# Spreading the w_out projection and the second norm of three sequence slabs over the attention pipeline of a two-layer transformer kernel

## The chip, the cores and the metric

The kernel runs on all 8 cores of one Trainium2 chip. The batch has 8 sequences, each core computes one of them through both layers, and the cores exchange nothing. The metric is the time of one execution on the device in microseconds, taken from the slowest core, as the median of several runs.

## What is computed

One sequence has 2048 positions of width 1024. The reference runs two layers; each is

```
h = rms_norm(x, norm1_w);  proj = h @ w_in            # 1024 -> 2564
ya = gated MLP mixer;  yb = SSD (state space) mixer;  yc = pooling mixer
yd = differential attention, 4 heads, causal, ALiBi bias:
     p0, p1 = two softmaxes per head;  o = (p0 - lam * p1) @ v;  rms_norm(o)
x = x + concat(ya, yb, yc, yd) @ w_out                # 1024 -> 1024
h = rms_norm(x, norm2_w)
x = x + (silu(h @ w_gate) * (h @ w_up)) @ w_down      # 1024 -> 2816 -> 1024
```

The change touches how the last mixer (differential attention), the product with `w_out` and the second norm are ordered in each of the two layers. What is computed stays the same.

## The kernel before, in words

Activations stay in SBUF with the feature dimension on partitions: `xT` (float32 residual), `hT` (normed input, bf16) and `mixT` (output of the mixers, bf16), each as 8 chunks of 128 features by 2048 positions. Work on them goes by four slabs of 512 positions. The kernel is written as one Python program that appends every instruction to the list of its engine in the order of the code and works out the semaphore waits from the regions that instructions read and write (in PSUM by whole banks). So each engine runs its instructions in exactly the order of the code, and an instruction that waits holds up all that is behind it on its engine. There is no scheduler.

The names of engines in rows: PE is TensorE (PEld its weight loads), ACT ScalarE, DVE VectorE, POOL GpSimd.

**Attention** (lines 840 to 944). The queries are cut into 8 super-blocks of 256 positions (`qs`). For each of them and each of 4 heads a loop runs over the key blocks of 128 that the causal mask and a cut-off of the ALiBi bias leave: 263 steps in a layer. A step is a score matmul (`emit_S`, 512 columns, since both softmax halves lie side by side; a second matmul adds the mask on the diagonal), an exponential of the score bank on ScalarE, and a value matmul (`emit_exp_pv`) that accumulates the head's output. Scores go in turn through three PSUM banks, `Sbanks`. The pipeline is three deep: the code emits the score matmul of step k+2, then the exponential and the value matmul of step k (`retire`). So the bank that step k has used is next written by the score matmul of step k+3.

Three steps behind the last step of a head its output is turned by eight small transposes (line 883, called T here). Behind the fourth head `epilogue_a` normalizes both halves of the super-block on VectorE and GpSimd, and six steps later `epilogue_b` transposes each half (line 906) and ScalarE copies it into `mixT`. So the attention part of a slab (two super-blocks) is complete nine steps into the next super-block.

**w_out and norm 2** (lines 950 to 961). Once attention is over, 32 units run, for each of 4 slabs 8 output chunks. A unit is 8 matmuls of 512 columns into one of six PSUM banks and one VectorE addition onto `xT`. The norm of a slab (`norm_slab`, line 452) is 8 squares on ScalarE, each followed by a matmul with ones that sums over partitions, then Ln and Exp on ScalarE (the inverse root), then 8 multiplications on VectorE into `hT`. The norm of slab s-1 stands behind the units of slab s, the last two norms stand together.

**FFN** (lines 966 on). Weights come in six groups of up to 4 column blocks through GpSimd's DMA queue into ring slots of the arena. The first group's gate and up weights go into ring slots 0 and 1, where the two halves of `w_out` lie until their last matmul; the slots behind hold the attention's tensors before. The first FFN step needs the gate weights for its first 8 matmuls, the up weights for the next 8, and `hT` of slab 0.

Of the kernel before, what the change touches and what calls it, by code (L numbers as in the profile page):

```python
# [11 lines left out]
AF = mybir.ActivationFunctionType  # L12
ALU = mybir.AluOpType
# [229 lines left out]
D = 1024  # L243
L = 2048
NT = 16
NS = 4
# [3 lines left out]
EPS = 1e-6  # L250
# [5 lines left out]
CP_N1W, CP_N2W, CP_CONVW, CP_CONVB, CP_DCOL, CP_SSMNW, CP_PSCALE, CP_QNW, CP_KNW, CP_BS = 0, 8, 16, 40, 46, 48, 50, 52, 53, 54  # L256
# [60 lines left out]
def build(nlayers=2, dbg=(), stop=None):  # L317
# [29 lines left out]
    P = Prog(nc, sem)  # L347

    xT = sb("xT", [128, 8, L], F32)
    hT = sb("hT", [128, 8, L], BF16)  # L350
    mixT = sb("mixT", [128, 8, L], BF16)
# [67 lines left out]
    def psbank(lo=0, hi=6):  # L419
        k = (lo, hi)  # L420
        v = psrot.get(k, 0)
        psrot[k] = v + 1
        return lo + v % (hi - lo)
# [25 lines left out]
        rs = bm.alloc([128, 512], F32)  # L449
        return sq, ms, rs  # L450

    def norm_slab(s, nw_off, bufs):
        sq, ms, rs = bufs
        sl = slice(s * 512, (s + 1) * 512)
        b = psbank()
        for c in range(8):
            P.act(sq[c % 2], xT[:, c, sl], AF.Square)
            P.mm(psA[:, b, :], onesb[:], sq[c % 2], start=(c == 0), stop=(c == 7))
        P.act(ms, psA[:, b, :], AF.Ln, scale=1.0 / D, bias=EPS)
        P.act(rs, ms, AF.Exp, scale=-0.5)  # L460
        for c in range(8):
            P.stt(hT[:, c, sl], xT[:, c, sl], colp[:, nw_off + c:nw_off + c + 1], rs, ALU.mult, ALU.mult)
# [28 lines left out]
    def layer(li, pre_normed=False):  # L491
# [409 lines left out]
        def epilogue_b(qb):  # L901
            ql = slice(qb * 128, (qb + 1) * 128)
            j = qb % 2
            ts0 = j * 2
            for jj in range(2):
                P.transpose(pst[:, ts0 + jj, :], onbs[j][:, jj * 128:(jj + 1) * 128], identb[:])
            P.copy('act', mixT[:, 6:8, ql], pst[:, ts0:ts0 + 2, :])

        pend = []
        deferred = []  # L910

        def fire(item):
            _, kind, args = item
            if kind == 'T':
                qs_, h_ = args
                emit_oT_transposes(qs_, h_)
                if h_ == 3:
                    epilogue_a(2 * qs_)
                    epilogue_a(2 * qs_ + 1)
                    deferred.append([6, 'E', 2 * qs_])  # L920
                    deferred.append([6, 'E', 2 * qs_ + 1])
            else:
                epilogue_b(args)

        def retire():
            pu, pb = pend.pop(0)
            emit_exp_pv(pu, pb)
            for d in deferred:
                d[0] -= 1
            ready = [d for d in deferred if d[0] <= 0]  # L930
            for d in ready:
                deferred.remove(d)
                fire(d)
            if pu[4]:
                deferred.append([3, 'T', (pu[0], pu[1])])

        for u in units:
            pend.append((u, emit_S(u)))
# [3 lines left out]
            retire()  # L942
        while deferred:
            fire(deferred.pop(0))

        if stop != 'D':
            dump('mix%d' % li, mixT)
# [1 line left out]

        nb = norm_bufs()  # L950
        for s in range(NS):
            sl = slice(s * 512, (s + 1) * 512)
            for c in range(8):
                half, cj = c // 4, c % 4
                b = psbank()
                for mc in range(8):
                    P.mm(psA[:, b, :], pO[half][:, mc, cj * 128:(cj + 1) * 128], mixT[:, mc, sl], start=(mc == 0), stop=(mc == 7))
                P.tt('dve', xT[:, c, sl], xT[:, c, sl], psA[:, b, :], ALU.add)
            if s >= 1:
                norm_slab(s - 1, CP_N2W, nb)  # L960
        norm_slab(NS - 1, CP_N2W, nb)

        dump('x1_%d' % li, xT)
        chk('wout')
# [174 lines left out]
```

How the kernel before makes its waits and increments, by code:

```python
        def run(engname, e):  # L157
            for waits, thunk, tok in plan[engname]:
                if thunk is None:
                    for s, v in waits:
                        e.wait_ge(semh[s], v)
                    continue
                for s, v in waits[:-1]:
                    e.wait_ge(semh[s], v)
                ins = thunk(e)
                if waits:
                    s, v = waits[-1]
                    ins._wait_ge(semh[s], v)
                if tok is None:
                    pass
                elif tok[0].startswith('d_'):
                    ins.then_inc(semh[tok[0]], 16)
                else:
                    ins.then_inc(semh[tok[0]], 1)
```

## Time and profile before

| | |
|---|---|
| median of 3 runs | 2691.66 us (2691.56 to 2691.91) |
| the profiled execution | 2690.67 us, the span of its slowest core 2688.8 us |
| spans of the 8 cores | 2682.9 to 2688.8 us |
| TensorE busy | 2143.3 us (80% of the span) |
| VectorE, ScalarE, GpSimd busy | 989.1, 873.7, 285.5 us |
| attention, first layer | 510.5 to 794.8 us |
| w_out and norm 2, first layer | 808.5 to 885.5 us |

The rows further down are from one profiled execution of the slowest core. All times in them are microseconds from the start of its span. A matmul of 512 columns is shown with its modelled duration, which is longer than its distance to the next one, so for a row of matmuls the distance between starts is what counts. The granted clock is a share of 2.4 GHz; 0.50 is 1.2 GHz.

### The profile page before, as it was taken

How to read it: one execution, taken by the hardware profiler on the slowest of the kernel's cores; microseconds unless marked ns; L12 is line 12 of the kernel's file. 1: busy time of each engine (PE TensorE's matmuls, PEld its weight loads, DVE VectorE, ACT ScalarE, POOL GpSimd, SP SyncE). 2: the span in 40 equal slices, each digit the busy share in tenths (PEclk: the TensorE clock that was granted, in tenths of full speed). 3: DMA queues.
4: the chain of work that ended last, by engine and by line, in shares of the span. 5: the costliest groups of instructions: out<-in, count | busy, mean ns of one | idle time of the engine just before them, and what ended most of it. 6: DMA issues, size and time to landing. Idle time of an engine off the chain costs nothing.

```text
span 2688.8 us, 26256 instructions; the slowest of 8 cores (2682.9 to 2688.8 us)
## 1 busy us (share of the span) xinstructions
PE 2143.3 (80%) x9828; PEld 940.5 (35%) x9828; DVE 989.1 (37%) x1912; ACT 873.7 (32%) x1512; POOL 285.5 (11%) x428
## 2 busy tenths in 40 slices
PE   4546755877879999999965486478778799999997
PEld 3212343433324344444312234343323334444443
DVE  2542065322114433334465403642221344333445
ACT  3322344446761211111142234354567231111111
POOL 0340032011000000000015102301110000000000
PEclk7677976878889999999977698696888899999999
DMA  6011010200000633211200201011000062213103
GB/s 152 10 17 16 1 24 0 32 0 1 1 0 11 90 48 43 36 18 23 26 0 1 32 0 24 1 16 16 1 1 0 1 94 32 38 25 48 24 1 125
DMA packets 56655, 69.19 MB, mean 26 GB/s; under 512 B 5456, under 2 KB 46416, under 8 KB 56528
## 3 DMA queue, kind: packets, MB, share of 16 engines
q0 software_dynamic: 51200, 49.63, 13.4%
q1 hardware_dynamic: 5328, 17.88, 2.0%
q8 instruction: 77, 1.26, 0.2%
q14 instruction: 50, 0.41, 0.1%
HBM read 108.75 MB, written 8.39 MB: 44 GB/s over the span
## 4 chain that ended last, share of the span: by engine, by line
PE 70%; DVE 13%; ACT 8%; POOL 4%; issue 3%; DMA 2%; ACTq 0%; DVEq 0%; POOLq 0%; SPq 0%
PE psA L197 63%; ACT s_arena L212 6%; DVE s_arena L215 5%; PE psA L201 3%; DVE s_arena L225 3%; POOL s_arena L215 3%; PE pst L201 2%; PE pst L197 2%; ACT s_arena L230 1%; DMA s_arena<-x 1%; POOL s_small L215 1%; DVE s_xT L215 1%; DVE s_hT L225 1%; DVE s_small L237 0%; DVE s_small L221 0%
## 5 line engine op out<-in xcount | busy, mean ns | idle before, releaser
L197 PE MATMUL psA<-s_hT,s_arena 128*128 128x512 bf16 x3712 | 843.4, 386 | 2.8 <-ACT s_arena L212 2.8
L197 PE MATMUL psA<-s_arena 128*128 128x512 bf16 (+3 forms) x1662 | 410.6, 366 | 274.5 <-POOL s_arena L215 130.8
L197 PEld LDWEIGHTS psA<-s_hT,s_arena 128*128 128x128 bf16 x3712 | 368.3, 99 | 452.5 <-issue 27.9
L212 ACT ACTIVATE s_arena<-psA 128x512 bf16<-128x512 f32 (+1 forms) x354 | 209.9, 593 | 950.2 <-PE psA L197 895.0
L197 PE MATMUL psA<-s_mixT,s_arena 128*128 128x512 bf16 x1920 | 450.6, 385 | 13.4 <-DVE s_xT L215 12.7
L215 DVE TENSOR_TENSOR s_xT<-s_xT,psA 128x512 f32<-128x512 f32 x448 | 303.9, 687 | 120.4 <-PE psA L197 114.3
L197 PEld LDWEIGHTS psA<-s_arena 128*128 128x128 bf16 (+1 forms) x1662 | 128.6, 111 | 540.4 <-ACT s_arena L212 188.4
L215 DVE TENSOR_TENSOR s_mixT<-s_arena,psA 128x512 bf16<-128x512 bf16 x176 | 121.0, 687 | 478.6 <-PE psA L197 475.8
L197 PEld LDWEIGHTS psA<-s_mixT,s_arena 128*128 128x128 bf16 x1920 | 165.9, 98 | 288.0 <-DVE s_xT L215 125.1
L212 ACT ACTIVATE s_arena<-psA,s_cF 128x512 bf16<-128x512 f32 x352 | 229.2, 691 | 54.4 <-PE psA L197 53.8
L215 POOL TENSOR_TENSOR s_arena<-s_arena 128x256 f32<-128x256 f32 (+2 forms) x160 | 119.1, 745 | 777.1 <-DVE s_arena L215 699.2
L231 DVE COPY s_arena<-psA 65x512 f32<-65x512 f32 (+2 forms) x50 | 33.5, 669 | 381.1 <-PE psA L197 364.4
L212 ACT ACTIVATE s_arena<-pst,s_cF 128x512 bf16<-128x512 f32 x174 | 120.2, 691 | 45.5 <-PE pst L197 45.5
L197 PE MATMUL psA<-s_arena,s_onesb 128*128 128x512 bf16 x144 | 67.8, 494 | 83.0 <-ACT s_arena L212 78.5
L201 PE MATMUL psA<-s_cF,s_arena 64*128 64x64 f32 (+1 forms) x384 | 105.2, 334 | 35.6 <-DMA s_arena<-x 32.5
L197 PE MATMUL psA<-s_arena,s_hT 128*128 128x512 bf16 (+2 forms) x768 | 126.7, 321 | 2.9 <-DVE s_arena L225 2.9
L212 ACT ACTIVATE s_arena<-s_arena 128x512 f32<-128x512 f32 (+2 forms) x150 | 92.2, 614 | 105.9 <-DVE s_arena L215 71.4
L212 ACT ACTIVATE s_arena<-s_xT 128x512 bf16<-128x512 f32 x128 | 73.3, 621 | 129.6 <-PE psA L197 117.7
L225 DVE SCALAR_TENSOR_TENSOR s_hT<-s_xT,s_colp,s_arena 128x512 bf16<-128x512 f32 x128 | 86.2, 746 | 74.0 <-ACT s_arena L212 74.0
L201 PE MATMUL pst<-s_identb,s_arena 128*128 128x128 bf16 x256 | 39.6, 272 | 89.6 <-DVE s_arena L225 69.0
L201 PEld LDWEIGHTS psA<-s_cF,s_arena 64*128 64x128 f32 (+1 forms) x384 | 62.2, 170 | 65.3 <-issue 41.5
L197 PEld LDWEIGHTS psA<-s_arena,s_hT 128*128 128x128 bf16 x768 | 64.6, 111 | 49.5 <-issue 35.2
(82 smaller groups left out, 1267.4 us busy)
## 6 DMA issues: line engine op xcount, KB each, us to landing
s_arena<-ffn_w_gate POOLq DMA_DIRECT2D x10, 1024.0 KB, 11.6
s_arena<-ffn_w_up POOLq DMA_DIRECT2D x10, 1024.0 KB, 15.2
s_arena<-ffn_w_down POOLq DMA_DIRECT2D x10, 1024.0 KB, 9.5
s_arena<-x SPq DMA_DIRECT2D x16, 512.0 KB, 4.5
s_arena<-w_in POOLq DMA_DIRECT2D x8, 1024.0 KB, 10.3
out<-s_arena SPq DMA_DIRECT2D x16, 512.0 KB, 2.7
s_arena<-w_out POOLq DMA_DIRECT2D x4, 1024.0 KB, 9.7
s_arena<-w_in POOLq DMA_DIRECT2D x4, 512.0 KB, 11.9
```

The lines of the kernel that those rows point to most:

```text
L197: return self.op('pe', lambda e: e.matmul(out, lhsT, rhs, start=start, stop=stop, **kw), reads=[lhsT, rhs], writes=[out])
L201: return self.op('pe', lambda e: e.transpose(out, in_, ident), reads=[in_, ident], writes=[out])
L212: return self.op('act', lambda e: e.activation(out, in_, func, **kw), reads=rd, writes=[out])
L215: return self.op(eng, lambda e: e.tensor_tensor(out, in0, in1, op), reads=[in0, in1], writes=[out])
L225: return self.op('dve', lambda e: e.scalar_tensor_tensor(out, in0, scalar, in1, op0, op1), reads=[in0, scalar, in1], writes=[out])
L230: return self.op(eng, lambda e: e.copy(out, in_), reads=[in_], writes=[out])
L231: return self.op(eng, lambda e: e.tensor_copy(out, in_), reads=[in_], writes=[out])
```

## The change

The units of w_out and the norms of slabs 0, 1 and 2 leave their place behind attention. When `epilogue_b` has completed a slab, its 8 units and its norm are put on a list (`fill`), and each following attention step takes one of them, behind its value matmul. The unit writes the score bank that the step has just used. The norm of such a slab (`norm_slab_inplace`) sums in that bank too, puts Ln and Exp back into the same bank, and its 8 multiplications read the inverse root from there; the squares go to two unused pieces of `hT`. Slab 3 stays behind attention: 8 units, then `norm_slab` as before.

```diff
--- before.py
+++ after.py
@@ -449,14 +449,15 @@
         rs = bm.alloc([128, 512], F32)
         return sq, ms, rs
 
-    def norm_slab(s, nw_off, bufs):
+    def norm_slab(s, nw_off, bufs, bank=None):
         sq, ms, rs = bufs
         sl = slice(s * 512, (s + 1) * 512)
-        b = psbank()
+        if bank is None:
+            bank = psA[:, psbank(), :]
         for c in range(8):
             P.act(sq[c % 2], xT[:, c, sl], AF.Square)
-            P.mm(psA[:, b, :], onesb[:], sq[c % 2], start=(c == 0), stop=(c == 7))
-        P.act(ms, psA[:, b, :], AF.Ln, scale=1.0 / D, bias=EPS)
+            P.mm(bank, onesb[:], sq[c % 2], start=(c == 0), stop=(c == 7))
+        P.act(ms, bank, AF.Ln, scale=1.0 / D, bias=EPS)
         P.act(rs, ms, AF.Exp, scale=-0.5)
         for c in range(8):
             P.stt(hT[:, c, sl], xT[:, c, sl], colp[:, nw_off + c:nw_off + c + 1], rs, ALU.mult, ALU.mult)
@@ -909,6 +910,42 @@
         pend = []
         deferred = []
 
+        interleave = stop is None
+        fill = []
+        wout_done = set()
+
+        cur_bank = [None]
+
+        def next_sbank():
+            return Sbanks[cur_bank[0]]
+
+        def wout_unit(s_, c, bank=None):
+            sl = slice(s_ * 512, (s_ + 1) * 512)
+            half, cj = c // 4, c % 4
+            if bank is None:
+                bank = next_sbank()
+            for mc in range(8):
+                P.mm(bank, pO[half][:, mc, cj * 128:(cj + 1) * 128], mixT[:, mc, sl], start=(mc == 0), stop=(mc == 7))
+            P.tt('dve', xT[:, c, sl], xT[:, c, sl], bank, ALU.add)
+
+        def enqueue_slab(s_):
+            for c in range(8):
+                fill.append(lambda s_=s_, c=c: wout_unit(s_, c))
+            fill.append(lambda s_=s_: norm_slab_inplace(s_, CP_N2W, next_sbank()))
+            wout_done.add(s_)
+
+        def norm_slab_inplace(s_, nw_off, bank):
+            assert s_ < NS - 1
+            sl = slice(s_ * 512, (s_ + 1) * 512)
+            sq = [hT[:, 0, (NS - 1) * 512:NS * 512], hT[:, 1, (NS - 1) * 512:NS * 512]]
+            for c in range(8):
+                P.act(sq[c % 2], xT[:, c, sl], AF.Square)
+                P.mm(bank, onesb[:], sq[c % 2], start=(c == 0), stop=(c == 7))
+            P.act(bank, bank, AF.Ln, scale=1.0 / D, bias=EPS)
+            P.act(bank, bank, AF.Exp, scale=-0.5)
+            for c in range(8):
+                P.stt(hT[:, c, sl], xT[:, c, sl], colp[:, nw_off + c:nw_off + c + 1], bank, ALU.mult, ALU.mult)
+
         def fire(item):
             _, kind, args = item
             if kind == 'T':
@@ -921,6 +958,8 @@
                     deferred.append([6, 'E', 2 * qs_ + 1])
             else:
                 epilogue_b(args)
+                if interleave and args % 4 == 3 and args // 4 < NS - 1:
+                    enqueue_slab(args // 4)
 
         def retire():
             pu, pb = pend.pop(0)
@@ -933,6 +972,9 @@
                 fire(d)
             if pu[4]:
                 deferred.append([3, 'T', (pu[0], pu[1])])
+            if fill:
+                cur_bank[0] = pb
+                fill.pop(0)()
 
         for u in units:
             pend.append((u, emit_S(u)))
@@ -942,6 +984,9 @@
             retire()
         while deferred:
             fire(deferred.pop(0))
+        while fill:
+            cur_bank[0] = psbank(0, 2)
+            fill.pop(0)()
 
         if stop != 'D':
             dump('mix%d' % li, mixT)
@@ -949,16 +994,11 @@
 
         nb = norm_bufs()
         for s in range(NS):
-            sl = slice(s * 512, (s + 1) * 512)
+            if s in wout_done:
+                continue
             for c in range(8):
-                half, cj = c // 4, c % 4
-                b = psbank()
-                for mc in range(8):
-                    P.mm(psA[:, b, :], pO[half][:, mc, cj * 128:(cj + 1) * 128], mixT[:, mc, sl], start=(mc == 0), stop=(mc == 7))
-                P.tt('dve', xT[:, c, sl], xT[:, c, sl], psA[:, b, :], ALU.add)
-            if s >= 1:
-                norm_slab(s - 1, CP_N2W, nb)
-        norm_slab(NS - 1, CP_N2W, nb)
+                wout_unit(s, c, bank=psA[:, psbank(), :])
+            norm_slab(s, CP_N2W, nb)
 
         dump('x1_%d' % li, xT)
         chk('wout')
```

In the first layer the lists are taken from in steps 32 to 40, 87 to 95 and 167 to 175, each time just behind the two halves of an epilogue. In the tables of order below `psA` and `pst` are PSUM (the score banks are two banks of `psA` and one of `pst`), `psA<-s_arena` or `pst<-s_arena` is a score or value matmul, `s_M` the mask, `psA<-s_mixT` a unit's matmul, `s_onesb` the sum of a norm, and a wait names the engine waited for (`c_dve` is VectorE, `c_act` ScalarE) or a weight ring slot.

TensorE in the first layer's attention from the T transposes of step 32 on, before:

```order
L197 MATMUL pst<-s_arena 128x512
L197 MATMUL pst<-s_M,s_identb 128x512
L197 MATMUL psA<-s_arena 128x512 [waits c_act]
L197 MATMUL psA<-s_arena 128x512
L197 MATMUL psA<-s_arena 128x512 [waits c_act]
L197 MATMUL psA<-s_arena 128x512
L197 MATMUL psA<-s_arena 128x512 [waits c_act]
L197 MATMUL pst<-s_arena 128x512
L197 MATMUL psA<-s_arena 128x512 [waits c_act]
L197 MATMUL psA<-s_arena 128x512
L197 MATMUL psA<-s_arena 128x512 [waits c_act]
```

and now:

```order
L197 MATMUL pst<-s_mixT,s_arena 128x512 [waits d_ring0]
L197 MATMUL pst<-s_mixT,s_arena 128x512 x7
L197 MATMUL pst<-s_arena 128x512 [waits c_dve]
L197 MATMUL pst<-s_M,s_identb 128x512
L197 MATMUL psA<-s_arena 128x512 [waits c_act]
L197 MATMUL psA<-s_mixT,s_arena 128x512 x8
L197 MATMUL psA<-s_arena 128x512 [waits c_dve]
L197 MATMUL psA<-s_arena 128x512 [waits c_act]
L197 MATMUL psA<-s_mixT,s_arena 128x512 x8
L197 MATMUL psA<-s_arena 128x512 [waits c_dve]
L197 MATMUL psA<-s_arena 128x512 [waits c_act]
```

Eight unit matmuls stand behind each value matmul, and the next score matmul waits for VectorE, which it did not before. At the end of the same list (steps 39 and 40) now:

```order
L197 MATMUL psA<-s_arena 128x512 [waits c_dve]
L197 MATMUL psA<-s_arena 128x512 [waits c_act]
L197 MATMUL psA<-s_hT,s_onesb 128x512 [waits c_act] x8
L197 MATMUL psA<-s_arena 128x512 [waits c_dve,c_act]
L197 MATMUL psA<-s_arena 128x512 [waits c_act]
L197 MATMUL pst<-s_arena 128x512
L197 MATMUL psA<-s_arena 128x512 [waits c_act]
```

The eight sums of the norm stand between a value matmul and the next score matmul.

TensorE at the end of the first layer's attention, from the last epilogue transposes on, before:

```order
L201 MATMUL pst<-s_identb,s_arena 128x128 [waits c_dve,c_act]
L201 MATMUL pst<-s_identb,s_arena 128x128
L197 MATMUL psA<-s_mixT,s_arena 128x512 [waits d_ring0]
L197 MATMUL psA<-s_mixT,s_arena 128x512 x6
L197 MATMUL psA<-s_mixT,s_arena 128x512 [waits c_act]
L197 MATMUL psA<-s_mixT,s_arena 128x512 x24
L197 MATMUL psA<-s_mixT,s_arena 128x512 [waits d_ring1]
L197 MATMUL psA<-s_mixT,s_arena 128x512 x15
```

and now:

```order
L201 MATMUL pst<-s_identb,s_arena 128x128 [waits c_dve,c_act]
L201 MATMUL pst<-s_identb,s_arena 128x128
L197 MATMUL psA<-s_mixT,s_arena 128x512 x6
L197 MATMUL psA<-s_mixT,s_arena 128x512 [waits c_act]
L197 MATMUL psA<-s_mixT,s_arena 128x512 x41
...
L197 MATMUL psA<-s_arena,s_onesb 128x512 [waits c_dve,c_act]
L197 MATMUL psA<-s_arena,s_onesb 128x512 [waits c_act] x7
L197 MATMUL psA<-s_hT,s_arena 128x512 [waits d_ring0,c_dve]
L197 MATMUL psA<-s_hT,s_arena 128x512 x7
L197 MATMUL psA<-s_hT,s_arena 128x512 [waits d_ring1,c_act]
```

Only 64 unit matmuls and one norm (8 sums) are left there, and the first FFN matmuls (`psA<-s_hT`), which wait for ring slots 0 and 1, follow at once.

## Rows read from the trace of the kernel before

**Rows 1.** Windows, first layer's attention and w_out stage: busy by engine, granted clock, DMA, GB/s

```profile
510.50:794.80 284.30, 229.10 (x863) 90.21 (x861) 50.99 (x141) 174.84 (x293) 25.09 (x29) 0.82 0.03 4
808.50:885.50 77.00, 70.61 (x290) 28.66 (x289) 37.24 (x56) 22.00 (x39) 5.08 (x6) 0.92 0.22 30
```

**Rows 2.** Timeline of ScalarE in attention: start, duration, instruction, idle before

```profile
578.88 1.26 ACT L212 ACTIVATE s_arena<-psA,s_cF 128x512 bf16<-128x512 f32 x2
...
642.70 0.70 ACT L212 ACTIVATE s_arena<-pst,s_cF 128x512 bf16<-128x512 f32 x1
```

**Rows 3.** Timeline of TensorE behind two epilogue transposes of the first layer's attention

```profile
566.75 0.37 PE L201 MATMUL pst<-s_identb,s_arena 128*128 128x128 bf16 x2 [4.79 <-DVE s_arena L225]
...
569.30 0.61 PE L197 MATMUL pst<-s_arena 128*128 128x512 bf16 x1
...
575.11 0.28 PE L201 MATMUL psA<-s_cF,s_arena 64*128 64x64 f32 x1
...
576.52 0.39 PE L197 MATMUL pst<-s_arena 128*128 128x512 bf16 x1
...
633.13 0.37 PE L201 MATMUL pst<-s_identb,s_arena 128*128 128x128 bf16 x2 [4.79 <-DVE s_arena L225]
...
635.15 0.36 PE L201 MATMUL psA<-s_cF,s_arena 64*128 64x64 f32 x1
...
637.09 1.03 PE L197 MATMUL psA<-s_arena 128*128 128x512 bf16 x2
```

**Rows 4.** Timeline of TensorE, w_out stage of the first layer

```profile
808.52 30.36 PE L197 MATMUL psA<-s_mixT,s_arena 128*128 128x512 bf16 x128
838.72 0.59 PE L197 MATMUL psA<-s_arena,s_onesb 128*128 128x512 bf16 x2
...
842.79 13.98 PE L197 MATMUL psA<-s_mixT,s_arena 128*128 128x512 bf16 x64
...
860.67 13.98 PE L197 MATMUL psA<-s_mixT,s_arena 128*128 128x512 bf16 x64
...
885.53 29.41 PE L197 MATMUL psA<-s_hT,s_arena 128*128 128x512 bf16 x128
```

**Rows 5.** Timeline of VectorE, same stage

```profile
838.92 0.69 DVE L215 TENSOR_TENSOR s_xT<-s_xT,psA 128x512 f32<-128x512 f32 x1 [1.04 <-PE psA L197]
844.36 5.39 DVE L225 SCALAR_TENSOR_TENSOR s_hT<-s_xT,s_colp,s_arena 128x512 bf16<-128x512 f32 x8 [4.75 <-ACT s_arena L212]
```

**Rows 6.** Timeline of TensorE in the first layer's query and key projection

```profile
462.17 1.89 PE L197 MATMUL psA<-s_hT,s_arena 128*128 128x512 bf16 x8
464.75 0.39 PE L197 MATMUL psA<-s_arena,s_bd32b 128*128 128x512 bf16 x1 [0.69 <-ACT s_arena L212]
```

**Rows 7.** Timeline of ScalarE, same stretch

```profile
464.10 0.60 ACT L212 ACTIVATE s_arena<-psA 128x512 bf16<-128x512 f32 x1 [0.41 <-PE psA L197]
```

**Rows 8.** Windows, query and key projection, and behind an epilogue wait

```profile
456.00:495.00 39.00, 29.63 (x126) 11.18 (x126) 18.74 (x27) 25.25 (x43) 0.00 (x0) 1.00 0.00 1
633.20:639.60 6.40, 5.72 (x18) 2.54 (x18) 0.00 (x0) 3.58 (x7) 0.00 (x0) 0.50 0.00 0
```

**Rows 9.** Timeline of GpSimd, first layer: issues of the FFN weights

```profile
868.04 0.94 POOL L142 DMA_DIRECT2D s_arena<-ffn_w_gate  x1 [60.75 <-PE psA L197]
874.95 0.87 POOL L142 DMA_DIRECT2D s_arena<-ffn_w_up  x1 [5.97 <-PE psA L197]
```

**Rows 10.** DMA issues to landing: gate and up weights, first layer; up, second

```profile
s_arena<-ffn_w_gate POOLq DMA_DIRECT2D x1, 1024.0 KB, 10.2
...
s_arena<-ffn_w_up POOLq DMA_DIRECT2D x1, 1024.0 KB, 11.3
...
s_arena<-ffn_w_up POOLq DMA_DIRECT2D x1, 1024.0 KB, 12.3
```

**Rows 11.** Timeline of TensorE, second layer: first w_out and first FFN matmuls

```profile
2108.69 30.51 PE L197 MATMUL psA<-s_mixT,s_arena 128*128 128x512 bf16 x128
...
2185.60 6.73 PE L197 MATMUL psA<-s_hT,s_arena 128*128 128x512 bf16 x22
```

## The prediction

> **What bounds the kernel now.** I read the busy shares by stage first, then the timelines of the stages that the change touches, then the DMA issues. In the first layer attention takes 284.3 us and TensorE is busy for 229.1 of them; the w_out stage takes 77.0 us, 70.6 of them busy [rows 1]. The reader is to see that TensorE has idle time in attention, and nearly none in the stage whose work is moved. The question is whether that idle time can be used.
>
> A step of attention is paced by ScalarE: two exponentials in a row take 1.26 us and one takes 0.70, so they follow at 0.57 us [rows 2]. TensorE's spacing of 512-column matmuls is 0.216 us: 64 take 13.98 [rows 4] and 8 take 1.89 [rows 6], so 56 take 12.09, and the tail of the last one is 1.89 - 7 x 0.216 = 0.38. At half clock the spacing is 0.427. A step's two matmuls take 0.43 us, so TensorE has some 0.14 us to spare in a step. The rest of its idle time is in lumps: before the second pair of epilogue transposes it waits 4.79 us for VectorE [rows 3]. Seven more such places follow the same pattern in a layer, some shorter. This lump lies ahead of the point where the moved units begin, since they are put on the list by that very epilogue.
>
> In the w_out stage the units run at 0.216 us a matmul and VectorE's additions are hidden, because six banks take turns. Between slabs TensorE loses only 842.79 - 838.72 = 4.07 us to a norm [rows 4], and its multiplications, 844.36 + 5.39 = 849.75, lie under the next slab's units [rows 4, 5].
>
> **What a moved unit costs.** Behind its 8 matmuls stands the score matmul of step k+3, which writes the same bank and must wait for VectorE's addition; the value matmul of step k+1, though ready, is queued behind it, and ScalarE runs dry after the two exponentials already fed. The same shape stands in the query projection: 8 matmuls end after 1.89 us, the next waits 0.69 [rows 6] for an activation of 0.60 [rows 7], so the two handovers cost 0.09. The addition takes 0.69 [rows 5], so I take a wait of 0.78; it is no shorter than the 0.69 of rows 6, and at most 1.0 if the handover to VectorE were three times as dear. A unit with its wait is 1.89 + 0.78 = 2.67 us, and with the step's two matmuls 3.10 us in place of 0.57.
>
> **What a moved norm costs.** The first sum starts at 838.72 in the stage before, the last multiplication ends at 849.75 [rows 4, 5]: 11.03 us, and 0.05 for the handover. Now the score matmul of step k+3 waits for the last of the 8 multiplications, since they read the bank, so all of it is on TensorE's path: 11.1 us. The trace has no such multiplication with the factor in PSUM; the bank operand of the addition in rows 5 makes it no dearer (0.69 against 5.39/8 = 0.67), so I keep the price, with 1 us to either side.
>
> **The clock.** Behind the epilogue wait the granted clock is 0.50 for 6.4 us [rows 8], in which TensorE is almost always busy. So the moved units begin at 1.2 GHz. Of the 6.4 us some 4.3 fall on the first unit, the step's two matmuls and part of the T transposes, 10 matmuls at 0.21 more: 2.1 us. Then full speed: the query projection, with a wait of 0.69 in each 2.81 us, shows 1.00 throughout [rows 8]. Behind a norm TensorE has again stood still for nearly 7 us (849.75 - 842.79), so the next 6.4 us of attention run at half clock, 0.85 us a step instead of 0.57: 7.5 x 0.28 = 2.1 us, and a T at 1.94 instead of 1.41 [rows 3], 0.5 more: 2.6 us. The bounds are half and double of these two terms.
>
> **The sum in attention.** Steps 32 to 40: TensorE is through with the T transposes at 569.30 in both versions [rows 3]. Now follow 8 units, 8 x 2.67 = 21.4; 8 score and 8 value matmuls, 3.5, and three mask matmuls, 0.6; a T, 576.52 - 575.11 = 1.4 [rows 3]; the clock, 2.1; the norm, 11.1. That is 609.4, and the exponential of step 43 starts 0.4 later, at 609.8. Before, it started at 578.88 + 0.57 = 579.45 [rows 2]. The first place costs 30.4 us. Steps 87 to 95: from the end of the transposes at 633.30, 21.4 + 3.5 + 0.4 (two masks) + 1.9 (T at half clock, 637.09 - 635.15) + 2.1 + 11.1 = 40.4, so the exponential of step 98 starts at 674.1; before it was at 642.70 [rows 2, 3]. It costs 31.4. Steps 167 to 175 are of the same shape and cost the same. With three times 2.6 behind the norms a layer loses 30.4 + 62.8 + 7.8 = 101.0 us, both layers 202.0. Covered are only the steps themselves (8 to 10 x 0.57) and the two exponentials already fed.
>
> **What the end of the stage gives back.** Before, the first w_out matmul is at 808.52, the first FFN matmul at 885.53 [rows 4], and the first one on the up weights 8 matmuls later. FFN's 128 matmuls take 29.41 instead of 127 x 0.216 + 0.38 = 27.81, so about 8 run at half clock: 3.4 us for these 8. From the first w_out matmul to the first up matmul are 80.4 us. Now only slab 3 is there. It starts at half clock, as slab 0 did before (30.36 - 27.81 = 2.55 us lost), runs 13.8 us, and its norm takes 4.07: TensorE is ready for the FFN after 20.4 us. Here a transfer comes out of cover. The gate weights go into the slot that the first half of `w_out` leaves, 868.04 - 860.67 = 7.4 us into slab 3 [rows 4, 9]; with 2.55 that is 9.9, and 10.2 us later [rows 10] they have landed, at 20.1, just in time. The up weights are issued at 874.95 - 860.67 + 2.55 = 16.8 and land 11.3 later, at 28.1 (12.3 and 29.1 in the second layer). TensorE has done its 8 gate matmuls by 22.3, waits some 6 us, and comes back at half clock, which costs 2.55 once more. So 80.4 us become 28.1 + 2.55 = 30.7: 49.7 us saved. In the second layer 2185.60 - 2108.69 + 3.4 = 80.3 [rows 11] become 31.7: 48.6 saved. The last norm's multiplications, exposed neither before nor now, lie under the FFN.
>
> **Total.** 202.0 - 98.3 = +103.7 us. The profiled execution took 2690.67 us, 1.0 below the median; 2690.67 + 103.7 = 2794, and with the median 2795. The bounds of the unknown terms, over both layers: the wait of a unit -4 to +11; the norm -6 to +6; the clock behind waits -14 to +28; the up weights from no wait at all, -17, to the landing being 5 us later, +10. They will not all fall on one side; I take about two thirds of the sums, -30 to +37: 2765 to 2832.
>
> **Rivals.** *The units slip into TensorE's idle time.* The place is the hand-back of the score bank: if the next score matmul did not have to stand still for it, 72 matmuls a slab would cost 72 x 0.216 = 15.6 us less 9 x 0.14 = 1.3 of spare time in the steps, 14.3 a slab, 85.8 for six; less 98.3 gives -12.5 and 2678 us, faster. It turns at 98.3 / 6 = 16.4 us a slab. For it speaks that 55 of 284 us are idle [rows 1]; against it, that the waits for VectorE are written into the list of TensorE and the big lump of idle time is spent before the first unit. 4 in 100.
>
> *The clock stays low through the units.* The query projection held 1.00 with a shorter wait than 0.78 [rows 6, 8]; a unit waits longer and hands one bank on, time after time. Were seven more units in each place at 1.2 GHz, each with 10 matmuls 0.21 us slower, it would be 6 x 14.7 = 88 us more, 2883 us. The Trainium skill, "TensorE: Matmul & The Clock Gate", section "A second HAM failure mode: psum-queue depth-cycling", says that short idle gaps between groups of 512-column matmuls which cycle through PSUM banks can make the clock go back and forth; by that rule this rival would come true, and the trace of the query projection does not agree with it. 6 in 100.
>
> *The FFN weights do not hold TensorE up*, because the transfer, without the norm work around it, lands earlier: 2 x (5.8 + 2.55) = 17 us less, 2778 us. For it: 10.2 us for the gate weights with the queue to themselves. Against it: the up weights took longer both times [rows 10]. 10 in 100.
>
> The forecast itself gets 80 in 100. Of it and the two slower rivals the range holds all but the second rival and some of the forecast's own tails. Differences below about 0.2% (5 us) can't be told from none here. Faster by more than that is the first rival alone, 0.04; between it and the forecast little lies, so same gets 0.02 and slower 0.94.
>
> **What would show it.** In the changed profile the additions onto `xT` in attention should have score matmuls waiting for them, 48 in both layers, some 0.8 us each, and 6 waits of about 7 us for the multiplications into `hT`. Attention should grow by about 101 us a layer, the time from the first matmul of slab 3 to the first up matmul should be 28 us with a wait of some 6 us for a DMA in it. The clock should be 1.00 in the later units and 0.50 for some 6 us behind each norm. The forecast is wrong if score matmuls don't wait for VectorE, or if the six places together cost under 98 us.

## The result and the profile after

The changed kernel took 2803.5 us (median of 10 runs, the lowest 2799.55), the kernel before 2691.8 us beside it: 1.0417 times as long, 95% interval 1.0401 to 1.0433. Some executions, and single cores in others, run at a lower granted clock and take longer, so the ratios leave such executions out and the column of undisturbed cores below leaves such cores out. The forecast was 2795 us with a range of 2765 to 2832. The profiled execution took 2799.55 us, its slowest core (core 5) 2798.0 us: 109.2 us more than the 2688.8 us of before, where 103.7 were worked out. Since attention starts 1.5 us later on this core, times below lie 1.5 us behind those of before for the same work.

The first place where units were moved to, in the timeline of TensorE (start, duration, instruction, idle time before it and what ended it):

```profile
568.25 0.37 PE L201 MATMUL pst<-s_identb,s_arena 128*128 128x128 bf16 x2 [4.79 <-DVE s_arena L225]
...
570.80 3.60 PE L197 MATMUL pst<-s_mixT,s_arena 128*128 128x512 bf16 x8
575.17 0.61 PE L197 MATMUL pst<-s_arena 128*128 128x512 bf16 x1 [0.78 <-DVE s_xT L215]
...
576.43 3.52 PE L197 MATMUL psA<-s_mixT,s_arena 128*128 128x512 bf16 x8
580.73 0.60 PE L197 MATMUL psA<-s_arena 128*128 128x512 bf16 x2 [0.78 <-DVE s_xT L215]
581.18 1.89 PE L197 MATMUL psA<-s_mixT,s_arena 128*128 128x512 bf16 x8
583.85 0.60 PE L197 MATMUL psA<-s_arena 128*128 128x512 bf16 x2 [0.78 <-DVE s_xT L215]
...
601.81 0.59 PE L197 MATMUL psA<-s_hT,s_onesb 128*128 128x512 bf16 x2
...
612.88 1.01 PE L197 MATMUL psA<-s_arena 128*128 128x512 bf16 x2 [6.84 <-DVE s_hT L225]
```

This is the place that [rows 3] show before. The 4.79 us in front of it are still there. Behind each unit the score matmul waits 0.78 us for VectorE, as forecast, and a unit with its step takes 583.85 - 580.73 = 3.12 us. From the first sum of the norm to the next score matmul are 612.88 - 601.81 = 11.07 us, 6.84 of them a wait. New against the forecast is the second unit: like the first it takes some 3.5 us and not 1.89, so nearly all of it too runs at half clock.

VectorE and ScalarE in the same place:

```profile
583.10 0.69 DVE L215 TENSOR_TENSOR s_xT<-s_xT,psA 128x512 f32<-128x512 f32 x1 [2.43 <-PE psA L197]
```

```profile
584.34 0.69 ACT L212 ACTIVATE s_arena<-psA,s_cF 128x512 bf16<-128x512 f32 x1 [2.43 <-PE psA L197]
587.45 0.69 ACT L212 ACTIVATE s_arena<-pst,s_cF 128x512 bf16<-128x512 f32 x1 [2.43 <-PE pst L197]
```

Exponentials that followed at 0.57 us [rows 2] now follow at 587.45 - 584.34 = 3.11 us, and ScalarE waits 2.43 us of it for TensorE. A VectorE addition of 0.69 us is as dear as in [rows 5].

The windows view of these 53 us (window; length; busy time and count of TensorE, its weight loads, VectorE, ScalarE and GpSimd; granted clock; DMA share and GB/s):

```profile
570.80:579.70 8.90, 8.12 (x20) 2.53 (x19) 0.69 (x1) 0.69 (x1) 0.00 (x0) 0.50 0.01 2
580.70:601.80 21.10, 16.37 (x72) 6.78 (x73) 4.81 (x7) 4.47 (x7) 0.00 (x0) 1.00 0.00 0
601.80:612.90 11.10, 2.96 (x10) 0.72 (x9) 5.36 (x8) 5.12 (x9) 0.00 (x0) 0.74 0.00 0
612.90:624.00 11.10, 10.27 (x27) 3.83 (x28) 0.69 (x1) 6.29 (x10) 0.00 (x0) 0.50 0.00 0
```

The clock is 0.50 for the first 8.9 us, nearly two units, 1.00 in the other six with their waits, and 0.50 again for 11.1 us behind the norm, where [rows 8] had led me to 6.4 us. The 5.36 us of VectorE in the third window are the norm's 8 multiplications (5.39 in [rows 5]).

The layer's other two places have the same waits, but not the same clock. TensorE's timeline there, each time down to the score matmul behind the norm, and the windows:

```profile
674.80 3.62 PE L197 MATMUL psA<-s_mixT,s_arena 128*128 128x512 bf16 x8
...
714.45 0.59 PE L197 MATMUL pst<-s_arena 128*128 128x512 bf16 x1 [6.85 <-DVE s_hT L225]
...
787.90 3.60 PE L197 MATMUL pst<-s_mixT,s_arena 128*128 128x512 bf16 x8
...
794.22 3.10 PE L197 MATMUL psA<-s_mixT,s_arena 128*128 128x512 bf16 x8
...
830.01 0.58 PE L197 MATMUL psA<-s_arena 128*128 128x512 bf16 x1 [6.85 <-DVE s_hT L225]
```

```profile
674.80:678.70 3.90, 3.61 (x10) 1.03 (x8) 0.25 (x1) 1.54 (x3) 0.00 (x0) 0.50 0.00 0
714.40:723.10 8.70, 8.65 (x24) 3.65 (x25) 0.00 (x0) 4.48 (x7) 0.00 (x0) 0.50 0.00 0
787.90:791.30 3.40, 3.40 (x10) 1.06 (x8) 0.00 (x0) 1.54 (x3) 0.00 (x0) 0.50 0.00 0
791.30:794.80 3.50, 2.72 (x14) 1.49 (x14) 0.69 (x1) 0.69 (x1) 0.00 (x0) 0.99 0.00 0
794.80:801.60 6.80, 6.02 (x16) 1.89 (x14) 0.69 (x1) 0.69 (x1) 0.00 (x0) 0.50 0.00 0
830.00:835.70 5.70, 5.69 (x14) 2.03 (x15) 0.69 (x1) 3.44 (x5) 0.00 (x0) 0.50 0.00 0
```

In the second place only the first unit is at half clock. In the third the clock is at one half for the first unit, goes up, falls again at 794.8, behind a 0.78 us wait and the eight small transposes of a T, and stays low for 6.8 us. Behind the norms it is low for 11.1, 8.7 and 5.7 us. From the first unit to the score matmul behind the norm the three places take 612.88 - 570.80 = 42.08, 714.45 - 674.80 = 39.65 and 830.01 - 787.90 = 42.11 us.

The end of the stage, which answers to [rows 4], and the weight issues on GpSimd, which answer to [rows 9]:

```profile
916.41 16.28 PE L197 MATMUL psA<-s_mixT,s_arena 128*128 128x512 bf16 x64
932.52 0.59 PE L197 MATMUL psA<-s_arena,s_onesb 128*128 128x512 bf16 x2
...
937.52 1.89 PE L197 MATMUL psA<-s_hT,s_arena 128*128 128x512 bf16 x8 [0.77 <-DMA s_arena<-ffn_w_gate]
```

```profile
926.08 0.94 POOL L142 DMA_DIRECT2D s_arena<-ffn_w_gate  x1 [10.90 <-PE psA L197]
932.99 0.87 POOL L142 DMA_DIRECT2D s_arena<-ffn_w_up  x1 [5.97 <-PE psA L197]
```

After its 8 gate matmuls TensorE waits 5.50 us for the up weights and goes on at 944.91: 28.5 us behind the first w_out matmul, against 80.4 before. The page's group of those matmuls in both layers (busy, mean ns of one | idle before, what ended most of it) shows this wait as the largest of its 14.4 us:

```profile
L197 PE MATMUL psA<-s_hT,s_arena 128*128 128x512 bf16 x3712 | 841.6, 385 | 14.4 <-DMA s_arena<-ffn_w_up 11.7
```

### The profile page after: what moved, and what is told of

Its sections match the earlier page's. It is cut to its first block, busy times and chain, and to the rows that moved or that the text cites. A ratio compares the mean times of both kernels' runs of the same rounds, so it can differ in the third digit from the quotient of the medians.

```text
span 2798.0 us, 26235 instructions; the slowest of 8 cores (2780.4 to 2798.0 us)
## 1 busy us (share of the span) xinstructions
PE 2173.8 (78%) x9828; PEld 944.6 (34%) x9828; DVE 991.4 (35%) x1912; ACT 877.1 (31%) x1512; POOL 285.4 (10%) x428
## 4 chain that ended last, share of the span: by engine, by line
PE 67%; DVE 14%; ACT 7%; POOL 4%; issue 4%; DMA 3%; ACTq 0%; DVEq 0%; POOLq 0%; SPq 0%
PE psA L197 59%; DVE s_arena L215 5%; ACT s_arena L212 5%; PE pst L197 3%; DVE s_arena L225 3%; PE psA L201 3%; POOL s_arena L215 3%; PE pst L201 2%; DVE s_xT L215 2%; DVE s_hT L225 2%; ACT s_arena L230 1%; DMA s_arena<-x 1%; POOL s_small L215 1%; DMA s_arena<-ffn_w_up 1%; DVE s_small L237 0%
## 5 line engine op out<-in xcount | busy, mean ns | idle before, releaser
L197 PE MATMUL psA<-s_hT,s_arena 128*128 128x512 bf16 x3712 | 841.6, 385 | 14.4 <-DMA s_arena<-ffn_w_up 11.7
L197 PE MATMUL psA<-s_arena 128*128 128x512 bf16 (+3 forms) x1662 | 416.9, 369 | 318.3 <-POOL s_arena L215 123.1
L197 PEld LDWEIGHTS psA<-s_hT,s_arena 128*128 128x128 bf16 x3712 | 367.6, 99 | 462.7 <-issue 39.2
L197 PE MATMUL psA<-s_mixT,s_arena 128*128 128x512 bf16 x1792 | 439.0, 393 | 14.5 <-DVE s_xT L215 12.4
L215 DVE TENSOR_TENSOR s_xT<-s_xT,psA 128x512 f32<-128x512 f32 x432 | 294.6, 688 | 190.6 <-PE psA L197 184.5
L215 DVE TENSOR_TENSOR s_mixT<-s_arena,psA 128x512 bf16<-128x512 bf16 x176 | 120.9, 688 | 489.0 <-PE psA L197 486.3
L197 PEld LDWEIGHTS psA<-s_mixT,s_arena 128*128 128x128 bf16 x1792 | 155.5, 100 | 281.1 <-DVE s_xT L215 124.8
L201 PE MATMUL pst<-s_identb,s_arena 128*128 128x128 bf16 x256 | 40.2, 276 | 90.5 <-DVE s_arena L225 70.3
L197 PE MATMUL psA<-s_arena,s_onesb 128*128 128x512 bf16 x96 | 46.7, 507 | 74.3 <-ACT s_arena L212 70.2
L197 PE MATMUL pst<-s_arena 128*128 128x512 bf16 x174 | 77.1, 443 | 26.2 <-DVE s_hT L225 13.7
L215 DVE TENSOR_TENSOR s_arena<-s_arena 128x256 f32<-128x256 f32 (+4 forms) x72 | 54.3, 754 | 75.3 <-ACT s_arena L230 41.0
```

The source lines that it names most:

```text
L197: return self.op('pe', lambda e: e.matmul(out, lhsT, rhs, start=start, stop=stop, **kw), reads=[lhsT, rhs], writes=[out])
L201: return self.op('pe', lambda e: e.transpose(out, in_, ident), reads=[in_, ident], writes=[out])
L215: return self.op(eng, lambda e: e.tensor_tensor(out, in0, in1, op), reads=[in0, in1], writes=[out])
```

## The experiments

Two stretches of the first layer tell more than whole times. *Attention* is counted from the first attention matmul into `pst` to the first w_out matmul behind attention, so it holds the last epilogue; *end* from there to the first FFN matmul on the up weights. They are read from the start times of matmuls on one undisturbed core, in the first layer; between such cores of one run attention differs by up to 3.3 us, and the end of the change by 4.6. On the two chips of the experiments the kernel before took 2709 to 2719 us, its undisturbed cores 2684 to 2690 as elsewhere, and the ratios from the third row on are to that.

| kernel | us, median of the runs compared, or those (first two rows: of all 10) | ratio to before, interval | undisturbed cores, us | attention | end |
|---|---|---|---|---|---|
| before | 2691.8 | 1 | 2684 to 2690 | 297.8 | 80.4 |
| the change | 2803.5 | 1.0417 (1.0401 to 1.0433) | 2780 to 2798 | 404.2 | 28.5 |
| norms behind attention | 2741.3 | 1.0112 (1.0085 to 1.0139) | 2731 to 2740 | 363.1 | 38.5 |
| bank read twice | 2835.9 | 1.0476 (1.0391 to 1.0562) | 2814 to 2823 | 414.1 | 28.8 |
| bank of its own | 2758.6 | 1.0170 (1.0146 to 1.0194) | 2736 to 2757 | 373.1 | 29.6 |
| up weights early | 2782.0, 2782.9 | none | 2772 to 2780 | 404.1 | 21.9 |
| late epilogue, on before | 2648.0 | 0.9768 (0.9751 to 0.9785) | 2622 to 2627 | 264.9 | 79.3 |
| late epilogue, on the change | 2743.5 (one run) | none | 2716 to 2728 | 365.8 | 28.1 |
| bank of its own + norms behind | 2725.8 | 1.0055 (1.0035 to 1.0075) | 2714 to 2724 | 355.5 | 40.2 |
| these two + late epilogue | 2656.8 | 0.9816 (0.9783 to 0.9850) | 2649 to 2656 | 317.9 | 40.1 |

The theory was that of the prediction: the units cost what they take plus a hand-back of the score bank, the norms lie on TensorE's path, and the clock falls behind long waits. The rivals stand in each expectation.

**Norms behind attention.** The units stay in attention, the norms of slabs 0 to 2 go back.

```diff
-            fill.append(lambda s_=s_: norm_slab_inplace(s_, CP_N2W, next_sbank()))
...
                 wout_unit(s, c, bank=psA[:, psbank(), :])
+                if wout_done and c in (1, 4, 7):
+                    norm_slab((1, 4, 7).index(c), CP_N2W, nb)
```

> The units of slabs 0 to 2 stay in attention, their three norms go back behind it, among the units of slab 3. Theory (bank hand-back): a moved norm holds TensorE for 11.1 us and leaves 11 us at half clock behind it, worth some 4; six of them away are -90 us; three norms a layer at the end cost 4.07 each, +24, but cover the wait for the up weights, -12. So about 78 us less than the changed kernel: 2724 us. Rival (what costs is only the extra TensorE work in a full pipeline): the norms' matmuls are 8 in 72, their place does not matter, at most -10 and +24 at the end: 2800 to 2815 us.

Attention fell by 404.2 - 363.1 = 41.1 us, 13.7 a norm. That equals the prediction's 11.1 for the norm and 2.6 for the clock behind it, but it is a net figure, since the clock inside the lists changed too. In the second list it now stays at one half for three units, behind the same 4.8 us wait and with none over 0.78 us since, while in the change it was one unit:

```profile
659.40:675.30 15.90, 14.34 (x38) 4.99 (x36) 1.38 (x2) 2.92 (x5) 0.00 (x0) 0.50 0.00 1
```

The gain of the whole was smaller than expected, some 55 us on undisturbed cores against 78. Both attentions together gave 82 us where 90 stood, and each end grew by some 10 us, where 12 in all stood: the three norms show there between slab 3's units, and now no wait for weights lies over them. The rival, 2800 to 2815 us, is out.

**Bank read twice.** A second VectorE read of each moved unit's bank (a copy into a part of `hT` that nobody needs then).

```diff
             P.tt('dve', xT[:, c, sl], xT[:, c, sl], bank, ALU.add)
+            if s_ < NS - 1:
+                P.copy('dve', hT[:, 2, (NS - 1) * 512:NS * 512], bank)
```

> Behind each moved unit's addition VectorE copies the same score bank once more to an unused piece of hT; the outputs stay as they are. Theory (bank hand-back): the next score matmul waits 0.6 to 0.69 us longer, 48 times: +29 to +33 us over the changed kernel, 2831 to 2835 us. Rival (the wait lies beside work that binds anyway): VectorE has room, 0 to +5 us, 2802 to 2807 us.

TensorE's timeline in the first place:

```profile
575.82 3.19 PE L197 MATMUL psA<-s_mixT,s_arena 128*128 128x512 bf16 x8
580.39 0.60 PE L197 MATMUL psA<-s_arena 128*128 128x512 bf16 x2 [1.38 <-DVE s_hT L231]
580.83 1.89 PE L197 MATMUL psA<-s_mixT,s_arena 128*128 128x512 bf16 x8
584.10 0.61 PE L197 MATMUL psA<-s_arena 128*128 128x512 bf16 x2 [1.38 <-DVE s_hT L231]
```

Every wait grew by the copy's 0.60 to 1.38 us, and a unit with its step now takes 584.10 - 580.39 = 3.71 us. So the hand-back of the bank sets the pace, and the rival that it is hidden is out. Of 24 x 0.60 = 14.4 us a layer the three places show 13.6, attention as a whole 9.9: the rest came back outside the lists, by what I did not follow. On undisturbed cores the kernel took some 27 us more, a little less than the 29 to 33 expected; the whole time's own interval is too wide to tell.

**A bank of its own.** While the list is worked off, and for 14 steps more, units and norm use one of the three score banks, and the score matmuls take turns on the other two.

```diff
-            b = s_rot[0] % 3
+            b = free.pop(0)
...
+            if fill and own[0] is None:
+                own[0] = pb
+            else:
+                free.append(pb)
+            if own[0] is not None:
+                if fill:
+                    cur_bank[0] = own[0]
+                    fill.pop(0)()
```

> While a list is worked off, and 14 steps longer, its units and the norm keep one score bank for themselves, and the scores alternate between the other two. Theory (bank hand-back): a unit's addition then lies beside the next score and value matmul, the next unit waits 0.35 us instead of 0.78 (-21 us in 48 units), no score matmul waits for a norm's multiplications (6 x 6.84 = -41 us) and the clock stays up behind it (-24); two banks instead of three slow 84 steps by 0.12 us, +10. Together -76 us against the changed kernel, 2726 us. Rival (TensorE work in a full pipeline): no gain, some +10 for the missing bank, 2802 to 2812 us.

Attention fell by 31.1 us in the first layer. No score matmul waits for a norm's multiplications any more: from the first sum to the next score matmul are 4.07 us instead of 11.07. The waits behind the units went down but not away, as the combined run further down shows in rows. The three places themselves are 38.4 us shorter than in the change, so 7.3 us came back outside them, where the scores take turns on two banks for 14 more steps; what two banks cost was not run by itself. The time came out some 30 us above what was expected, though far from the rival.

**Up weights early.** In the first group the up weights go into ring slot 2, which attention leaves, and are issued first; the down weights go into slot 1.

```diff
+            su, sd = (2, 1) if gi == 0 else (base + 1, base + 2)
+            if gi == 0:
+                wu = load_piece(su, wu_d[li][:, j0 * 128:(j0 + n) * 128].rearrange("(c p) n -> p c n", p=128), n * 128)
```

> The first group's up weights go to ring slot 2, which attention leaves, and are issued first; its down weights take slot 1. Theory (the transfer has come out of cover): the wait of 5.5 us before the first up matmul, and 0.8 before the first gate matmul at most, go away, with some 2 us of half clock: -12 to -17 us over both layers, 2785 to 2790 us. Rival (the transfer only exposes something else, such as the last norm or the gate weights, which now share the queue): 0 to -4 us, 2798 to 2802 us.

TensorE's timeline at the end of the stage:

```profile
916.01 16.26 PE L197 MATMUL psA<-s_mixT,s_arena 128*128 128x512 bf16 x64
...
936.45 8.79 PE L197 MATMUL psA<-s_hT,s_arena 128*128 128x512 bf16 x40
```

No wait for a DMA is left; gate and up matmuls run in one row at full clock (40 in 8.79 us). The end is 6.6 us shorter in the first layer, the half clock behind it is gone, and the first layer's attention is unchanged. The whole gained 16 to 20 us, near the 17 at which the third rival of the prediction had priced this wait. Some of that may be luck: the second layer's attention is 399.0 us here and 403.7 on the profiled core of the change (396.0 to 403.7 on its cores), which this edit does not explain.

**Late epilogue, on the kernel before.** One number, in two lines.

```diff
-                    deferred.append([6, 'E', 2 * qs_])
+                    deferred.append([14, 'E', 2 * qs_])
```

> The kernel before, with one number changed: the epilogue transposes of a half slab stand 14 steps behind the last T transposes of the slab instead of 6. The theory is that TensorE's wait of 4.79 us for VectorE ahead of the second pair of epilogue transposes, and the half clock of 6.4 us behind it, are on the path of attention: 7 or 8 such places in a layer at 2.5 to 5 us each, less some 2 us where a T of the next head now comes first, give 40 to 70 us in both layers, about 2640 us, and no half clock where those transposes stand. The rival is that this wait lies beside ScalarE's chain or only moves to another place: 2685 to 2700 us.

TensorE's timeline around the epilogue transposes:

```profile
569.46 0.28 PE L201 MATMUL pst<-s_identb,s_arena 128*128 128x128 bf16 x2
570.20 0.29 PE L201 MATMUL pst<-s_identb,s_arena 128*128 128x128 bf16 x2 [0.46 <-ACT s_mixT L230]
570.33 0.38 PE L197 MATMUL psA<-s_arena 128*128 128x512 bf16 x1
```

The view of waits (engine, tile and line that wait, who is waited for: us in total, times, longest) has this group in the kernel before, and then with the late epilogue:

```profile
PE pst L201 <- DVE s_arena L225: 69.0, 17, 4.8
```

```profile
PE pst L201 <- DVE s_arena L225: 10.3, 4, 4.7
```

The 4.79 us [rows 3] became 0.46, and in both layers 69.0 - 10.3 = 58.7 us of these waits are gone, and the kernel is some 62 us faster than before, within the 40 to 70 expected; the rival is out. So the idle time of attention was worth having. It did not lie where the change put its units.

**Late epilogue, on the change.**

> The same number changed (14 instead of 6) in the changed kernel, so that the list of units is started without the 4.79 us wait ahead of it. If the half clock at the head of each place comes from that wait, the first two units run at 0.216 us a matmul and the place loses its clock term, 10 matmuls a unit at 0.21 us, 4.2 us, six times, 25 us, beside what the same edit gives in the kernel before less the some 2 to 3 us that the half clock cost there: about 2730 us. The rival is that TensorE starts every list at half clock whatever stands ahead of it: then the first two units show about 0.5 and the gain is no more than that of the same edit in the kernel before.

Its edit is the one above. TensorE's timeline and the windows of the first place (the timeline's last line is the last unit of the third place):

```profile
582.92 1.89 PE L197 MATMUL psA<-s_mixT,s_arena 128*128 128x512 bf16 x8
585.60 0.60 PE L197 MATMUL psA<-s_arena 128*128 128x512 bf16 x2 [0.78 <-DVE s_xT L215]
...
620.85 1.87 PE L197 MATMUL psA<-s_arena 128*128 128x512 bf16 x4 [6.84 <-DVE s_hT L225]
...
800.68 3.21 PE L197 MATMUL pst<-s_mixT,s_arena 128*128 128x512 bf16 x8
```

```profile
582.90:609.80 26.90, 20.64 (x93) 8.42 (x93) 6.18 (x9) 7.18 (x12) 0.00 (x0) 1.00 0.00 0
609.80:620.90 11.10, 2.96 (x10) 0.73 (x9) 5.36 (x8) 5.71 (x10) 0.00 (x0) 0.81 0.00 0
620.90:637.30 16.40, 15.57 (x43) 6.25 (x44) 5.83 (x18) 7.82 (x12) 3.48 (x4) 0.50 0.01 2
```

Without the wait ahead of it the first unit takes 1.89 us, and the clock is 1.00 through all eight. The place, from the first unit to the score matmul behind the norm, is 620.85 - 582.92 = 37.93 us; in the change it is 42.08. Of the difference, 4.15 us, some 0.4 is one mask matmul more in the change's list; the rest is the clock at the head of the place. In the second place 1.7 us are gained. In the third the clock still falls inside the list, in the last unit (3.21 us), again right behind a T. Behind the norm, where the long wait is left, the clock is 0.50 for 16.4 us in the first place. The edit gives attention 404.2 - 365.8 = 38.4 us in the change and 297.8 - 264.9 = 32.9 in the kernel before, 5.5 us a layer more, so the rival is out: the half clock at the head of a list comes from the wait ahead of it. The one run compared is 13 us above the 2730 expected, its undisturbed cores 2 to 14 below it.

**A bank of its own and norms behind attention.**

> The changed kernel with two edits together: the norms of slabs 0 to 2 stand behind attention again, among slab 3's units, and the 24 moved units of a layer use one score bank kept for them alone, while the score matmuls take turns on the other two. The theory is that the change lost its time in two separate places, the norms on TensorE's path (82 us by the first edit alone) and the hand-back of the score bank (48 times 0.78 us, 37 us): together 2803 - 82 - 37 = 2684 us, within 10 us of the kernel before, and no wait of 0.78 us before a score matmul. The rival is that what the bank of its own gave was the norms' time alone: then nothing is added and the time is about 2744 us.

Both edits are shown above. TensorE's timeline in the first place:

```profile
582.38 1.90 PE L197 MATMUL pst<-s_mixT,s_arena 128*128 128x512 bf16 x8 [0.35 <-DVE s_xT L215]
584.12 0.59 PE L197 MATMUL psA<-s_arena 128*128 128x512 bf16 x2
585.06 1.90 PE L197 MATMUL pst<-s_mixT,s_arena 128*128 128x512 bf16 x8 [0.35 <-DVE s_xT L215]
```

My 2684 us was some 40 us too low, the rival's 2744 some 18 too high. The score matmuls no longer wait for VectorE, but the next unit does: the one bank has to be added before it can be written again, and the step's two matmuls cover only 0.43 of the 0.78 us. A unit with its step takes 2.68 us instead of 3.12. I had taken the whole wait as gone where only its covered part goes. Attention gained 363.1 - 355.5 = 7.6 us over the norms' edit alone in the first layer, though the three lists themselves, from the first unit to the last, are 16.1 us shorter: 8.5 us came back outside them, where the scores have two banks for some more steps, as in the run with a bank of its own.

**All three edits.**

> The two edits of the run before (norms behind attention, a bank of their own for the units) and the epilogue transposes at 14 steps instead of 6. By the theory the gains add: about 2684 less what the later epilogue gives in the kernel before, with the first units at full clock, 2625 to 2640 us, so that moving the units would then be worth a little or nothing over the kernel before with the late epilogue alone. By the rival, that the late epilogue only moves its wait, about 2685.

Against the late epilogue alone, attention is 317.9 - 264.9 = 53.0 us longer and the end 79.3 - 40.1 = 39.2 us shorter in the first layer. With the clock up, no norm in attention and about half of the bank's wait covered, a unit still costs 53.0 / 24 = 2.2 us in attention and gives back 1.6 us at the end; the price of two banks is part of that. The 2656.8 us lie between the theory (2625 to 2640, built on the 2684 that was too low) and the rival (about 2685): over the run before, the late epilogue gave 69 us, so its gain did add. The run lies behind the late epilogue alone by about 28 us on undisturbed cores (2649 to 2656 against 2622 to 2627). Of the kernels tried, the fastest is the kernel before with the late epilogue.

## Why the prediction was right, and where its sizes were off

**The unit, 2.67 us.** Right: wait 0.78, matmuls 1.89 at full clock. The bank read twice shows that this wait moves one for one with what VectorE does to the bank.

**The norm, 11.1 us, and the clock behind it, 2.6.** The norm is right: 11.07 us in the timeline. The clock behind it was booked too short: 11.1, 8.7 and 5.7 us at one half, 25.5 in the first layer where three times 6.4, or 19.2, stood. That taking the norms out gave 13.7 each, the very sum of the two terms, is in part luck, since the clock inside the lists changed with it.

**The clock at the head of a place, 2.1 us.** This was the term most out: "Of the 6.4 us some 4.3 fall on the first unit". The 6.4 us of [rows 8] are those of the second place. The trace of the kernel before shows longer stretches behind the same wait at the first and the third:

```profile
566.70:574.70 8.00, 7.73 (x23) 3.52 (x24) 0.69 (x1) 4.97 (x8) 0.00 (x0) 0.50 0.00 0
714.20:721.50 7.30, 6.62 (x21) 2.87 (x20) 0.00 (x0) 4.41 (x8) 0.00 (x0) 0.50 0.00 0
```

And one length does not fit all places of the change: inside the lists the clock is at one half for 8.9, 3.9 and 3.4 + 6.8 us. At half clock a matmul takes 0.21 us longer, and about 19, 8 and 21 of them ran so: by this estimate 3.9, 1.7 and 4.5 us, 10.1 in the layer where 6.3 were booked. What sets the length is open. In the second and third places the first unit stands right behind the long wait, and the clock was up 4.1 and 3.6 us behind that wait, before or just as the first 0.78 us wait came; in the first place a T and such a wait lie in the stretch. No run separates the two.

**Attention as a whole.** 101.0 us a layer worked out; 404.2 - 297.8 = 106.4 measured in the first layer, 107.4 in the second. The three places take 42.08 + 39.65 + 42.11 = 123.8 us where 40.1 + 40.4 + 40.4 = 120.9 were worked out, 2.9 of the 5.4 us. The other 2.5 lie outside them, where the longer half clock behind the norms is.

**The end of the stage, 98.3 us saved.** Right: the up weights were issued 932.99 - 916.41 = 16.6 us behind the first w_out matmul (16.8 forecast), TensorE waited 5.50 for them (some 6) and went on after 28.5 (28.1); the matmuls behind took 1.7 us longer than at full clock (2.55 booked). With that 80.4 became 30.2, and 80.3 became 30.7 in the second layer: 99.8 us saved. On the other cores of the same run the 28.5 us are 24.8 to 29.4, so the figure is not as close as it looks.

**The sum.** 106.4 + 107.4 - 99.8 = 114.0, where 103.7 stood. The rest of the 109.2 is outside the parts that I priced: 1.5 us more ahead of attention, and 6.2 us less between the first FFN and the second attention, which I did not follow; the two profiles are of different cores, and cores of one run differ by up to 2.5 us there. So part of the closeness of 103.7 to 109.2 is luck.

**The rivals.** *Units slip into idle time*: no, 0.78 us waits behind each, and even the best arrangement tried left a unit 0.6 us dearer in attention than at the end. *The clock stays low through the units*: not as the rival had it, though it came true in part. In the first place the clock is 1.00 in six of eight units, but of the some 91 us of the three lists 23 are at one half, and in the third place 6.8 of them came after the clock had been up. The Trainium skill, "TensorE: Matmul & The Clock Gate", section "A second HAM failure mode: psum-queue depth-cycling", says that short gaps between groups of 512-column matmuls which cycle through banks can make the clock go back and forth; with 0.78 us in every 3.12 the first place's trace does not agree, and the third's does: up at 791.3, down at 794.8, up at 801.6, with no wait over 0.78 us. *The FFN weights do not hold TensorE up*: they did, 5.50 us; removing it gave about the 17 us that stood there.

## What to carry to other kernels

Idle time of an engine can be used only where it lies: before moving work into a stage, look at what TensorE waits for at that very place, since here 69 us of waits in both layers stood ahead of epilogue transposes and the units went in behind them. Work that is put into a step in the bank of that step adds its whole time and the hand-back of the bank to the step's pace; count both against what it costs where it stands. A long wait costs its length and then, here, 4 to 16 us at half clock, so removing such waits (by one number in the code) gave 62 us, while each interleaving tried was slower than the same kernel without it.

## What was not expected of the hardware

How long the granted clock stays at one half behind a long wait differed from place to place. Behind 4.79 us it was 8.0, 6.4 and 7.3 us in the kernel before, and in the change 11.5 us, where a T, a unit and its 0.78 us wait followed, and 4.1 and 3.6 us, where a unit followed at once. Behind the 6.84 us of a norm it was 5.7 us where no T stood in the stretch, 8.7 and 11.1 us with one T, and 16.4 us with two (late epilogue). In the third place it also fell without a long wait, in the change and with the late epilogue, both times within 0.6 us of the end of a T. Whether these small transposes have to do with it no run tests. Waits of 0.78 us in each 3.12 us, six in a row in the first place of the change and eight with the late epilogue, left the clock at 1.00.
